# Paged latent attention: another order of the work inside the four slots of a paged step

**Profiler page.** One profiled execution on the slowest core, in us unless ns is written; L12 is line 12 of the kernel. 1 busy time (PEld: TensorE's weight loads), 2 busy tenths in 40 slices (PEclk: granted clock), 3 DMA queues, 4 the chain that ended last, 5 costly groups with the idle time before them and its releaser, 6 DMA issues. The chain is left out here.

```text
span 1353.0 us, 25936 instructions
## 1 busy us (share of the span) xinstructions
PE 1295.4 (96%) x9479; PEld 741.5 (55%) x9479; DVE 716.1 (53%) x1781; ACT 459.0 (34%) x1108; POOL 152.1 (11%) x182
## 2 busy tenths in 40 slices
PE   6999999889999999999989998999999999989898
PEld 3545677656665666664544445666544444445343
DVE  3000448644566666564647776877666666530321
ACT  3001354233343433332434433433444444310220
POOL 0000326400010102033302240000000000000000
PEclk9999999989999999998989999999999999998899
DMA  6422121111111111310231113321233212101000
GB/s 208 158 70 60 33 63 32 53 37 38 37 38 37 37 36 38 72 37 18 67 106 40 45 48 100 107 95 36 86 116 116 85 55 64 39 0 35 16 16 35
DMA packets 82994, 81.48 MB, mean 60 GB/s; under 512 B 18946, under 2 KB 76611, under 8 KB 82868
## 3 DMA queue, kind: packets, MB, share of 16 engines
q1 hardware_dynamic: 80452, 73.87, 18.2%
q10 hardware_dynamic: 2416, 5.96, 1.3%
HBM read 75.72 MB, written 4.07 MB: 59 GB/s over the span
## 5 line engine op out<-in xcount | busy, mean ns | idle before, releaser
L502 PE MATMUL PS<-wk,c_T 128*128 128x512 f32 x1024 | 502.6, 614 | 0.0
L632 DVE TENSOR_REDUCE ssq<-sq__69 128x8 f32<-128x512 f32 x256 | 175.5, 685 | 223.0 <-ACT sq__69 L557 220.2
L502 PEld LDWEIGHTS PS<-wk,c_T 128*128 128x128 f32 x1024 | 177.1, 193 | 166.2 <-issue 150.3
L557 ACT ACTIVATE sq__69<-PS 128x512 f32<-128x512 f32 x256 | 152.7, 596 | 306.9 <-PE PS L502 306.9
L1491 PE MATMUL PS<-xnT,w_ring 128*128 128x276 f32 x416 | 101.0, 400 | 0.0
L1329 PE MATMUL PS<-w_ring,xnT 128*128 128x424 f32 x256 | 96.6, 535 | 0.9 <-DVE xnT L985 0.9
L455 PE MATMUL PS<-cst,c_ring 128*128 128x128 f32 x512 | 82.0, 284 | 10.2 <-DVE c_T L623 6.2
L1491 PEld LDWEIGHTS PS<-xnT,w_ring 128*128 128x128 f32 x416 | 77.8, 190 | 20.6 <-issue 4.1
L455 PEld LDWEIGHTS PS<-cst,c_ring 128*128 128x128 f32 x512 | 59.7, 146 | 52.9 <-issue 23.9
L1329 PEld LDWEIGHTS PS<-w_ring,xnT 128*128 128x128 f32 x256 | 48.8, 194 | 45.5 <-issue 45.5
L2697 PE MATMUL PS<-w_g,nT 128*128 128x512 f32 x128 | 56.0, 594 | 0.0
(11 more groups left out here) (533 smaller groups left out, 1839.2 us busy)
## 6 DMA issues: line engine op xcount, KB each, us to landing
c_ring<-in_cache_ckv SPq DMA_DIRECT2D x256, 128.0 KB, 2.8
w_ring<-in_w_in SPq DMA_DIRECT2D x4, 1696.0 KB, 12.3
w_ring<-in_w_in SPq DMA_DIRECT2D x9, 512.0 KB, 5.0
r_ring<-in_cache_kpe SPq DMA_DIRECT2D x256, 16.0 KB, 1.8
w_o<-in_w_out SPq DMA_DIRECT2D x8, 512.0 KB, 4.1
w_g<-in_w_ple_gate SPq DMA_DIRECT2D x8, 512.0 KB, 3.6
xn<-in_x_prompt SPq DMA_DIRECT2D x4, 512.0 KB, 10.9
w_ring<-in_w_in SPq DMA_DIRECT2D x2, 1024.0 KB, 6.1
```

The source lines that it names most:

```text
L502: mm = pe.matmul(PS[:, NORM[v % 2], :], c_T[:, u % 2, k, t * P:(t + 1) * P], wk[:, k], start=(k == 0), stop=(k == 1))
L557: nc.scalar.activation(sq_[:, v % 2, :], PS[:, NORM[v % 2], :], ACT.Square).then_inc(no_sb, 1)
L632: dve.tensor_reduce(ssq[:, u % 2, t * H:(t + 1) * H], sq_[:, v % 2, :].rearrange("p (h c) -> p h c", h=H), AX.X, ALU.add).then_inc(red_sb, 1)
```

**Starting point.**

- median of 3 runs: 1353.2 us (1346.31 to 1353.28)
- the profiled execution: its time: 1355.08 us
- its span: 1353.0 us
- PE busy: 1295.4 us (96%)
- DVE busy: 716.1 us (53%)
- ACT busy: 459.0 us (34%)
- mean granted clock of TensorE: 0.977
- norms on PE, 1024 matmuls: 502.6 us
- reductions of the norms on DVE, 256: 175.5 us, 685 ns each
- squares of the norms on ACT, 256: 152.7 us, 596 ns each

**Reference program.**

```python
def _decompress(c_kv, w_ukv, g_kn):
    kv = jnp.einsum('btc,chd->bthd', c_kv, w_ukv)
    return _rmsnorm(kv[..., :NOPE], g_kn), kv[..., NOPE:]

def _attn_partial(qn, qp, kn, kp, v, mask):
    s = (jnp.einsum('bqhd,bkhd->bhqk', qn, kn) + jnp.einsum('bqhr,bkr->bhqk', qp, kp)).astype(jnp.float32) * SCALE
    ...
    m = jnp.max(s, axis=-1)
    e = jnp.exp(s - m[..., None])
    return m, jnp.sum(e, axis=-1), jnp.einsum('bhqk,bkhd->bhqd', e, v.astype(jnp.float32))

    def step(carry, phys):          # once per page of each sample sequence
        c_blk = cache_ckv[layer, phys]
        kp_blk = cache_kpe[layer, phys]
        kn_blk, v_blk = _decompress(c_blk, w_ukv, g_kn)
        return _merge(carry, _attn_partial(qn, qp, kn_blk, kp_blk, v_blk, None)), None
```

**Modification.** In the stream of PE the norms now come first in each slot. The turn of the rotary keys moves from slot three to the head of slot one, the products from slot four to slot two, where the weighted sums of an earlier step follow them; the turns of the next step's latents move from the heads of slots one and two to the ends of slots three and four. ACT and DVE follow: ACT now copies the first half of the turned latents and DVE the second, DVE after its reduction of slot four. The tile of the products is doubled (`dots_s` by parity of the step) and takes the place of `sc`; the ring of rotary keys shrinks from four to three.

```diff
@@ -432,11 +432,13 @@
                     sp.sem_inc(slot_taken, 1)
                 if u >= ahead_pages:
                     latent_pages(u, page)
+                if u >= R_RING:
+                    sp.wait_ge(tn_ps, u - R_RING + 1)
                 for x in range(GT):
                     p4 = slice(32 * x, 32 * x + 32)
-                    sp.dma_start(r_ring[p4, u % RING, :],
+                    sp.dma_start(r_ring[p4, u % R_RING, :],
                                  io["cache_kpe"][bass.ds(page[x], 1)].rearrange("o (p t) c -> (o p) (t c)", t=GT)
-                                 ).then_inc(r_in[u % RING], 16)
+                                 ).then_inc(r_in[u % R_RING], 16)
                 yield
 
         def pages_pe():
@@ -445,10 +447,8 @@
             def turn_c(u, k):
                 if k == 0:
                     pe.wait_ge(c_in[u % RING], 16 * GT * (u // RING + 1))
-                    if u == 1:
-                        pe.wait_ge(k1_sb, 1)
-                    if u >= 2:
-                        pe.wait_ge(rp_sb, u - 1)
+                    if u >= 1:
+                        pe.wait_ge(rp_sb, u)
                 else:
                     pe.wait_ge(k0_sb, u + 1)
                 for t in range(GT):
@@ -456,12 +456,9 @@
                 mm.then_inc((k0_ps, k1_ps)[k], 1)
 
             def turn_r(u):
-                pe.wait_ge(r_in[u % RING], 16 * GT * (u // RING + 1))
-                if u + 1 < NSTEP:
-                    pe.wait_ge(k1_sb, u + 2)
-                else:
-                    pe.wait_ge(rp_sb, u)
-                pe.transpose(PS[:, TURN, 0:P], r_ring[:, u % RING, :], ident).then_inc(tn_ps, 1)
+                pe.wait_ge(r_in[u % R_RING], 16 * GT * (u // R_RING + 1))
+                pe.wait_ge(k1_sb, u + 1)
+                pe.transpose(PS[:, TURN, 0:P], r_ring[:, u % R_RING, :], ident).then_inc(tn_ps, 1)
 
             def dots(u):
                 pe.wait_ge(tn_sb, u + 1)
@@ -510,22 +507,21 @@
             for u, t in slots:
                 ahead = u + 1 < NSTEP
                 if t == 0:
-                    if ahead:
-                        turn_c(u + 1, 0)
+                    turn_r(u)
                     if u >= 2:
                         turn_weights(u - 2)
+                if t == 2:
+                    if u >= 1:
+                        turn_scale(u - 1)
+                norms(u, t)
                 if t == 1:
-                    if ahead:
-                        turn_c(u + 1, 1)
+                    dots(u)
                     if u >= 2:
                         values(u - 2)
-                if t == 2:
-                    turn_r(u)
-                    if u >= 1:
-                        turn_scale(u - 1)
-                if t == 3:
-                    dots(u)
-                norms(u, t)
+                if t == 2 and ahead:
+                    turn_c(u + 1, 0)
+                if t == 3 and ahead:
+                    turn_c(u + 1, 1)
                 yield
             turn_weights(NSTEP - 2)
             yield
@@ -542,8 +538,8 @@
             act = nc.scalar
 
             def turned_c(u):
-                act.wait_ge(k1_ps, u + 1)
-                nc.scalar.copy(c_T[:, u % 2, 1, :], PS[:, TURN, :]).then_inc(k1_sb, 1)
+                act.wait_ge(k0_ps, u + 1)
+                nc.scalar.copy(c_T[:, u % 2, 0, :], PS[:, TURN, :]).then_inc(k0_sb, 1)
 
             def turned_r(u):
                 act.wait_ge(tn_ps, u + 1)
@@ -577,28 +573,22 @@
                     act.wait_ge(vv_ps, u)
                 nc.scalar.copy(ew[:], PS[:, MISC, at_t]).then_inc(ew_sb, 1)
 
+            turned_c(0)
             yield
-            turned_c(0)
             yield
             for u, t in slots:
                 ahead = u + 1 < NSTEP
                 if t == 0:
+                    turned_r(u)
                     if u >= 2:
                         turned_weights(u - 2)
                     if u >= 1:
                         roots(u - 1)
-                    square(u, t)
-                if t == 1:
-                    if ahead:
-                        turned_c(u + 1)
-                    square(u, t)
-                if t == 2:
-                    turned_r(u)
-                    square(u, t)
-                if t == 3:
-                    if u >= 1:
-                        weights(u - 1)
-                    square(u, t)
+                if t == 3 and u >= 1:
+                    weights(u - 1)
+                square(u, t)
+                if t == 2 and ahead:
+                    turned_c(u + 1)
                 yield
             turned_weights(NSTEP - 2)
             yield
@@ -619,12 +609,14 @@
                 dve.wait_ge(dve_a, score_n[0])
 
             def turned_c(u):
-                dve.wait_ge(k0_ps, u + 1)
-                dve.tensor_copy(c_T[:, u % 2, 0, :], PS[:, TURN, :]).then_inc(k0_sb, 1)
+                dve.wait_ge(k1_ps, u + 1)
+                dve.tensor_copy(c_T[:, u % 2, 1, :], PS[:, TURN, :]).then_inc(k1_sb, 1)
 
             def dotted(u):
                 dve.wait_ge(rp_ps, u + 1)
-                dve.tensor_copy(dots_s[:].rearrange("p x c -> p (x c)"), PS[:, TURN, P:3 * P]).then_inc(rp_sb, 1)
+                if u >= 2:
+                    dve.wait_ge(eq_sb, u - 1)
+                dve.tensor_copy(dots_s[:, u % 2].rearrange("p x c -> p (x c)"), PS[:, TURN, P:3 * P]).then_inc(rp_sb, 1)
 
             def reduce(u, t):
                 v = u * GT + t
@@ -665,24 +657,23 @@
                 dve.scalar_tensor_tensor(out=acc[:, b, :], in0=acc[:, b, :], scalar=ms[:, 3:4],
                                          in1=PS[:, MISC, at_v], op0=ALU.mult, op1=ALU.add).then_inc(acc_sb, 1)
 
+            yield
             turned_c(0)
-            yield
             dve.memset(c_ring[:, :, :, KVL:KVL + 1], 1.0).then_inc(ring_ready, 1)
             yield
             for u, t in slots:
                 ahead = u + 1 < NSTEP
-                if t == 0:
-                    if ahead:
-                        turned_c(u + 1)
-                    if u >= 1:
-                        scales(u - 1)
-                if t == 1 and u >= 2:
-                    merge(u - 2)
+                if t == 0 and u >= 1:
+                    scales(u - 1)
                 if t == 2 and u >= 1:
                     score(u - 1)
-                if t == 3:
+                reduce(u, t)
+                if t == 1:
                     dotted(u)
-                reduce(u, t)
+                    if u >= 2:
+                        merge(u - 2)
+                if t == 3 and ahead:
+                    turned_c(u + 1)
                 yield
             merge(NSTEP - 2)
             yield
```

```diff
@@ -130,6 +130,7 @@
 STEPS = NPG // GT
 NSTEP = BS * STEPS
 RING = 4
+R_RING = 3
 QH = H * TS
 NORM, TURN, MISC = (0, 1), 2, 3
 CHUNK_SLOTS = (NT - 1) * 17
...
@@ -769,8 +760,8 @@
             def _(act):
                 act.preload_act_table_set(LN_EXP)
                 act.dma_start(cst[:, 0:NFIRST], io["consts"][:, 0:NFIRST]).then_inc(first_in, 16)
-                act.dma_start(norm_row[:], io["rows"][:, 0:D].to_broadcast([P, D])).then_inc(first_in, 16)
-                act.wait_ge(first_in, 32)
+                act.dma_start(norm_row[:], io["rows"][:, 0:D].to_broadcast([P, D])).then_inc(norm_in, 16)
+                act.wait_ge(first_in, 16)
 
                 def squares(i):
                     n = tile_rows[i]
...
@@ -1932,6 +1923,8 @@
             sp.wait_ge(wkv_sb, 1)
             store(sp, io["wkv_prompt"].rearrange("h v k -> v h k"), wkv_t[:].rearrange("v j x k -> v (j x) k"))
             on_sp.go(SEQ_SLOTS - 5)
+            sp.wait_ge(gh_ps, PAIRS)
+            sp.dma_start(wukv2[:], io["w_ukv"].rearrange("(k p) c -> p k c", p=P)).then_inc(w_lat2, 16)
             for b in range(BS):
                 sp.wait_ge(so_sb, b + 1)
                 store(sp, io["wkv_sample"][b].rearrange("h v k -> v h k"),
...
@@ -2210,7 +2203,6 @@
 
         def lat_sp(sp):
             sp.dma_start(wuq2[:], io["w_uq"].rearrange("(k p) c -> p k c", p=P)).then_inc(w_lat2, 16)
-            sp.dma_start(wukv2[:], io["w_ukv"].rearrange("(k p) c -> p k c", p=P)).then_inc(w_lat2, 16)
             on_sp.go(3)
             for i in range(NP):
                 sp.wait_ge(c_norm, i + 1)
@@ -2249,6 +2240,8 @@
                 on_pe.go(2)
                 pe.wait_ge(ct_act, i + 1)
                 pe.wait_ge(ct_dve, i + 1)
+                if i == 0:
+                    pe.wait_ge(w_lat2, 32)
                 if i >= 2:
                     pe.wait_ge(qt_act, i - 1)
                 for half in range(2):
```

More of the change, by code:

```diff
@@ L245, in build @@
         ssq = place("ssq", [P, 2, GT * H])
-        dots_s = place("dots_s", [P, 2, P])
+        dots_s = place("dots_s", [P, 2, 2, P])
         rep = place("rep", [P, GT * QH])
-        sc = place("sc", [P, P])
         ew_q = place("ew_q", [P, P])
@@ L254, in build @@
         r_T = place("r_T", [P, P])
-        r_ring = place("r_ring", [P, RING, GT * ROPE])
```

(22 more changed lines are left out.)

**Forecast.** PE, 96% busy, was taken to bound the kernel. Waits where steps run alone 33, less 4 saved, waits elsewhere 20, less 15 saved, less 11 for waits gone and earlier start: +23, so 1376 us, between 1342 and 1402.

**Effect.** The kernel now needs 5.2% more time.

The changed kernel takes 1422.2 us (median of 4 runs, 1419.9 to 1423.65) against 1353.2 us: the ratio is 1.052, 95% interval 1.049 to 1.055. Its profiled execution took 1419.9 us with a span of 1417.8 us, 64.8 us more than before.

What follows compares the result with a forecast made beforehand.

Steps and rivals of the forecast that it cites:

- Two new waits per step: Rotary keys' turn in slot one awaits DVE's copy, the scale's turn in slot three the merge; together +33 us.
- The count of lone steps: Ahead of the output projection paged steps run alone for 59 slots, 14.5 steps, where any new PE wait adds time.
- The net of 2.0 us per step: Per paged step running alone: two waits of together 2.3 us, less 0.3 us saved; +33 less 4 us there.
- The waits' sizes: Square, reduction and copy take 2.0 us, PE's turns fill 0.60: about 1.4 us; the wait for the merge about 0.9.
- Fewer changes between norms and small products: One change fewer per step on PE saves 0.3 us, 19 us over 64 steps, 4 us where steps run alone.
- Outside the lone stretch: In the other 49 steps waits add 20 us; savings of 15 and 11 us come off.
- Work of other stages between the slots: Roughly 0.85 us per slot hides the merge wait and much of the copy wait, leaving 49 x 0.4 = +20 us.
- The wait for wukv: PE's wait for wukv, 3.9 us, goes; the earlier start may give 1 us.
- The way to a faster kernel that was named: Foreign work hides all outside the alone stretch; waits there cost 1 us per step: 1338 us; chance of faster 0.2.

**Why the prediction had the direction right and the size wrong.**

A paged step is four slots, and a slot is one tile of norms (long matmuls) and one or two small pieces such as turns (transposes on PE). In the lone stretch, behind the prompt attention, these steps run with no work of other stages between them.

The main cause of the 69 us: the norms were put ahead of the small pieces in each slot. Whatever PE needs back from DVE then starts after the norms, with nothing long left to cover it, and PE waits twice in a paged step (1.72 and 1.05 us in the lone stretch), 107.6 us over the whole span. With every small piece put back ahead of the norms, in the same new slots, the kernel took 1332.5 us instead of 1422.2; with the turns alone put back 1364.6, with products and weighted sums alone 1392.5. So the new order cost 89.7 us, and the rest of the change gave 20.7 us back (1353.2 to 1332.5), which leaves 69.

- Two new waits per step were forecast, on a PE without slack. That held. In the lone stretch of the changed kernel the turn of the rotary keys waits 37.8 us for DVE's copy and the turn of the scales 24.2 us for the merge. Taking both away shortened that stretch from 281.5 to 221.4 us, 60.1 for 62.0 us of waiting.
- The count of lone steps: this is the step that failed most. The forecast took 59 slots, 14.5 steps, to run ahead of the output projection; that was miscounted from the sizes of the stages, with 66 slots for the prompt attention, which takes 34 (2 + 8 heads x 4 tiles). 90 slots run there, 22.5 steps, and the trace before shows as much: 223.2 us between the last of the attention's sums and the last norms, at 9.86 us a step. The net of 2.0 us per step that was forecast (two waits of 2.3 less 0.3 saved) makes 45 us over 22.5 steps instead of 29.
- The waits' sizes: taken as 1.4 and 0.9 us, measured as 1.72 and 1.05. The first was computed as if all 0.60 us of turns filled the time after the norms. In the trace of the changed kernel the turns start 0.26 us before the square does, so only 0.34 us of them cover the 2.06 us from the square's start to PE's resumption.
- Fewer changes between norms and small products: estimated at 0.3 us per step. Before and with every piece ahead of the norms the lone step takes 9.86 and 9.77 us, and the changed kernel's 12.46 us with waits of 2.77 leaves 9.69: 0.1 to 0.2 us. Together with the longer waits this makes 2.6 us per step instead of 2.0, another 13 us: 22.5 x 2.6 = 58, as measured.
- Outside the lone stretch: 6 us of gain forecast (20 us of waits against 26 of savings), 8.4 us of loss measured up to its start. Savings were of about the forecast size: with all pieces ahead of the norms, the kernel reaches the lone stretch 20.8 us earlier than the kernel before did. The new order cost 29.2 us there (956.4 less 927.2), not 20. Work of other stages between the slots was to hide the second wait and much of the first. There was more of it than assumed, about 1.7 us per slot before the change and not 0.85 (165 tiles of norms start between 258.3 and 946.9 us, 4.17 us apart, and 2.46 us of that is the slot's own), and it hid less: ahead of the lone stretch the first wait still shows 30.3 us in 27 waits, the second 15.2 us in 11. In the prompt attention, from 820 to 957 us, the first is 8.0 us in 8 waits and the second is absent. In the one such step read, matmuls of the attention follow the turns, but the square starts 1.01 us after the turns do (917.79 to 918.80) where it starts 0.26 us after them in a lone step, as ACT is first busy with the attention's exponential (until 918.42 us) and two small activations; PE still waits 1.00 us. Why the waits stay elsewhere was not read.
- The wait for wukv, 3.9 us, is gone, and PE starts 1.4 us earlier (first turn at 10.6 instead of 12.0 us), as forecast. Not forecast was a new wait of 3.0 us for the load of the first rotary keys, which PE now turns ahead of the first norms.
- The way to a faster kernel that was named, 1338 us with other stages' work hiding everything outside the lone stretch and DVE running ahead, did not occur. DVE could not run ahead, because its copy stood behind a reduction that needed the last norms. With the copy alone moved ahead of that reduction and PE left as it was, the time fell to 1388.2 us and the wait from 1.72 to 0.88 us.

The Trainium skill says in "PSUM — Partial Sum Buffer", section "Engine vs sequencer instructions", that the queue of VectorE is strictly first in, first out, and that matmuls start in program order. This case's traces agree: DVE's copy of turns that were done at 1102.39 us began at 1103.28, behind the reduction, and the norms behind the waiting turn did not start ahead of it.

What stays open: which parts of the 20.8 us saved ahead of the lone stretch belong to the earlier loads, to the side-by-side products and to the new slots, and whether the granted clock (0.977 on average before, 0.982 with every piece ahead of the norms) has a share in them. No run took these apart.

**What to carry to other kernels.**

Where one engine is the bottleneck and others hand results back to it, issue the short piece whose result it will need before the long piece, and let the long piece cover the copy; on the helping engine, put the copy that the bottleneck waits for ahead of work whose result nobody needs yet. Before adding up a cost per step, count the steps of the stretch without slack from the trace (its length over the length of a step) as well as from the code: here the miscount made 16 of the 42 us by which the growth of the profiled time (64.8 us against 23) was missed. A new placement and a new order inside a slot are two changes: with the old order, the new placement and the earlier loads together made the kernel 1.4% faster, and the new order cost about 90 us more.

**What the runs showed of the hardware.**

In the lone stretch idle time of PE and run time were exchanged almost one for one: 62.0 us of waits for 60.1 us of its 281.5 us. With the turns alone put back 37.8 us of waits went and the stretch became 35.9 us shorter (936.6 to 1182.2 us, 245.6 us); with the products and weighted sums alone put back it was 24.2 us for 23.8 (954.3 to 1212.0 us, 257.7 us). PE was idle for 22% of that stretch in the changed kernel, in gaps of 1.05 and 1.72 us, and the granted clock stayed at 1.00.

Products and weighted sums side by side gained little: with every piece ahead of the norms it takes 1.33 us from the first product to the next norms (1015.27 to 1016.60), against 0.89 and 0.57 us where they stood in two slots before (1002.25 to 1003.14 and 1007.78 to 1008.35).
